# SwiGLU stages of a decoder layer: first group by plain products, weight sums one at a time, casts moved to ScalarE

**Profiler page.** The page is one execution under the profiler, slowest core; times in us unless marked ns, Lnnn a source line. Parts: engine busy times, 40 slices in busy tenths (PEclk is TensorE's granted clock), DMA queues, the critical chain, the costliest instruction groups (busy, mean ns, idle before and its releaser), DMA issues.

```text
span 1595.0 us, 28886 instructions
## 1 busy us (share of the span) xinstructions
PE 1507.1 (94%) x11119; PEld 1389.7 (87%) x11119; DVE 977.2 (61%) x2058; ACT 508.0 (32%) x1153; POOL 508.5 (32%) x559
## 2 busy tenths in 40 slices
PE   7999999999999998899977999999999999999998
PEld 7986799999996765687767999999999999999986
DVE  2008599999965664563574665556655466555676
ACT  4336523222145564361452212212222221222310
POOL 3620256322110002443265332433333333333420
PEclk9999999999999999799988999999999999999999
DMA  6210231222316015533001101211012120120212
GB/s 186 71 45 17 66 101 40 73 86 81 103 46 257 28 28 140 149 127 109 27 14 40 54 27 53 68 38 55 28 54 67 29 65 27 54 65 29 81 70 79
DMA packets 102071, 110.73 MB, mean 69 GB/s; under 512 B 16650, under 2 KB 89486, under 8 KB 101938
## 3 DMA queue, kind: packets, MB, share of 16 engines
q1 hardware_dynamic: 101298, 106.80, 21.4%
q0 software_dynamic: 640, 2.10, 0.4%
HBM read 88.82 MB, written 19.95 MB: 68 GB/s over the span
## 4 chain that ended last, share of the span: by engine, by line
PE 46%; DVE 8%; issue 3%; POOL 1%; ACT 1%; DMA 0%; DVEq 0%; ACTq 0%
PE bank L2049 21%; PE bank L2085 12%; PE bank L1666 5%; PE bank L2344 3%; DVE hidden L2225 1%; DVE gate_up L2174 1%; DVE gate_up L2171 1%; DVE weight_sum L2170 1%; DVE hidden_split L2237 1%; DVE hidden_split L2233 1%; PE bank L1167 1%; PE bank L2335 0%; PE bank L1170 0%; POOL x_sums L1830 0%; ACT weight_split L1962 0%
## 5 line engine op out<-in xcount | busy, mean ns | idle before, releaser
L2049 PE MATMUL bank<-x_split,weight_split 128*128 128x272 f32 (+1 forms) x2112 | 270.8, 287 | 24.5 <-ACT product L2104 12.5
L2049 PEld LDWEIGHTS bank<-x_split,weight_split 128*128 128x128 f32 x2112 | 264.7, 190 | 27.2 <-issue 17.0
L1966 POOL TENSOR_TENSOR weight_split<-gate_up,weight_split 128x512 fp32r<-128x512 f32 x132 | 174.9, 1329 | 327.8 <-ACT weight_split L1962 327.2
L2631 PE MATMUL bank<-w_split,xT_split 128*128 128x256 f32 (+1 forms) x1950 | 247.7, 284 | 3.7 <-POOL w_split L2864 2.0
L2631 PEld LDWEIGHTS bank<-w_split,xT_split 128*128 128x128 f32 (+1 forms) x1950 | 234.3, 187 | 8.3 <-issue 3.8
L2085 PE MATMUL bank<-hidden_split,weight_split 128*128 128x352 f32 x1296 | 211.6, 323 | 10.9 <-DVE y_acc L2303 9.7
L2085 PEld LDWEIGHTS bank<-hidden_split,weight_split 128*128 128x128 f32 x1296 | 207.6, 188 | 13.3 <-issue 13.3
L2049 PE MATMUL bank<-x_sums,weight_split 128*128 128x272 f32 (+1 forms) x1584 | 204.2, 288 | 8.7 <-POOL weight_split L1966 8.7
L2049 PEld LDWEIGHTS bank<-x_sums,weight_split 128*128 128x128 f32 x1584 | 199.8, 192 | 9.2 <-POOL weight_split L1966 9.2
L1962 ACT ACTIVATE weight_split<-gate_up 128x512 fp32r<-128x512 f32 x132 | 82.1, 631 | 375.2 <-DVE gate_up L2174 130.4
L2969 DVE TENSOR_SCALAR_CACHE_REDUCE chosen<-scores,level 128x384 uint8<-128x384 f32 (+2 forms) x198 | 174.3, 943 | 1.2
(11 more groups left out here) (347 smaller groups left out, 2065.4 us busy)
## 6 DMA issues: line engine op xcount, KB each, us to landing
w_unit<-in_w_in_dram SPq DMA_DIRECT2D x15, 1024.0 KB, 5.6
gate_up<-in_w_gate_dram SPq DMA_DIRECT2D x22, 512.0 KB, 3.7
gate_up<-in_w_up_dram SPq DMA_DIRECT2D x22, 512.0 KB, 3.8
down_weight<-in_w_down_dram SPq DMA_DIRECT2D x36, 256.0 KB, 2.7
scratch_dram<-feature_stage SPq DMA_DIRECT2D x36, 176.0 KB, 1.8
scores<-in_x_prompt_dram SPq DMA_DIRECT2D x8, 512.0 KB, 4.6
out_dram<-stage SPq DMA_DIRECT2D x32, 128.0 KB, 1.7
out_weight<-in_w_out_dram SPq DMA_DIRECT2D x16, 256.0 KB, 6.2
```

Of the source, the lines that this page charges most:

```text
L1966: pool.tensor_tensor(slot(e, 1), part_source(e), slot(e, 0).bitcast(F32), ALU.subtract).then_inc(slot_lo, 1)
L2049: mm = pe.matmul(PS[BANK_OF[j] + c][:, 0:CW[c]], slot(e, a)[:, k, :], XPARTS[j][:, b, k, CO[c]:CO[c] + CW[c]], start=(j in BEGINS and k == ...
L2631: mm = pe.matmul(out, tokens, w[:, b, k, :], start=((k, a, b) == terms[0]), stop=((k, a, b) == terms[-1]))
```

**Starting point.**

| | before |
|---|---|
| median of 3 runs | 1594.36 us (1591.87 to 1595.99) |
| profiled execution | 1596.7 us, span 1595.0 us |
| TensorE matmul busy | 1507.1 us (94%) |
| VectorE (DVE) busy | 977.2 us (61%) |
| ScalarE busy | 508.0 us (32%) |
| GpSimd busy | 508.5 us (32%) |
| mean granted TensorE clock | 0.984 |

**Reference program.**

```python
def block_output(x, h_m, h_a, w_out, ln1_g, ln1_b, w_gate, w_up, w_down, ln2_g, ln2_b):
    mix = jnp.concatenate([h_m, h_a], axis=-1).astype(x.dtype)
    x = layer_norm(ALPHA * x + mix @ w_out, ln1_g, ln1_b)
    ff = (jax.nn.silu(x @ w_gate) * (x @ w_up)) @ w_down
    return layer_norm(ALPHA * x + ff, ln2_g, ln2_b)
```

**Modification.** The first group's gate and up stages are made of eight plain block products each, in a new order over six banks, with four weight blocks each instead of seven. The token sums that the later groups need are made meanwhile, as wide operations by halves of the columns. DVE's weight sums are issued one at a time between other operations. The high parts of the SwiGLU results (`hidden_split`) are made by ScalarE, and DVE makes their low parts later. At the start of a gate or up stage ScalarE copies the first product ahead of the weight parts that follow. In the last stage TensorE begins with the products of the last group but one, for two tiles of tokens. Shown is the core of the diff; the counts of semaphores follow it.

```diff
-        parts = [(kind, g, j) for kind, g in stages for j in range(4 if kind == "down" else 7)]
+        parts = [(kind, g, j) for kind, g in stages for j in range(4 if kind == "down" or g == 0 else 7)]
...
+        FIRST_ORDER = {"gate": [(0, 0, 0), (0, 0, 1), (0, 1, 0), (0, 1, 1), (1, 0, 0), (1, 0, 1), (1, 1, 0), (1, 1, 1)],
+                       "up": [(0, 1, 0), (0, 1, 1), (0, 0, 0), (0, 0, 1), (1, 1, 0), (1, 1, 1), (1, 0, 0), (1, 0, 1)]}
+        FIRST_BANKS = (0, 1, 5, 2, 3, 4)
...
+            def highs_of(t):
+                for f, b, h, c in pieces_of(t):
+                    dve.wait_ge(nm["nput"], 2 * t + f + 1)
+                    dve.tensor_copy(b[:, 0, :, c], yh[:, 4 * f:4 * f + 4, h, c]).then_inc(x1_hi, 1)
...
+            for t in range(TILES - 2):
                 lows(t)
             low_part(pool, 0)
             low_part(pool, 1)
-            lows(TILES - 3)
+            lows(TILES - 2)
             low_part(pool, 2)
-            low_part(pool, 3)
-            low_part(pool, 4)
-            lows(TILES - 2)
-            low_part(pool, 5)
-            lows(TILES - 1)
+            lows(TILES - 1, 1)
+            for e in (3, 4, 5):
+                low_part(pool, e)
+            for s in range(3):
+                token_lows(s)
+            low_part(pool, 6)
+            low_part(pool, 7)
+            for s in range(3, 6):
+                token_lows(s)
+            low_part(pool, 8)
+            low_part(pool, 9)
+            token_lows(6)
+            low_part(pool, 10)
+            token_lows(7)
...
+        def token_sum(s):
+
+            b, b_raw = ((T3, T3_raw), (T2, T2_raw), (T4, T4_raw), (T1, T1_raw))[s % 3 if s < 6 else 3]
+            c = s // 3 if s < 6 else s - 6
+            return b, b_raw, slice(CO[c], CO[c] + CW[c])
...
+            def first_matrix(kind):
+                for idx, (m, h, c) in enumerate(FIRST_ORDER[kind]):
+                    no = 8 * (kind == "up") + idx
+                    pe.wait_ge(slot_lo, part_no[kind, 0, 2 * m + 1] + 1)
+                    if kind == "gate" and m == 0:
+                        pe.wait_ge(x1_lo, lows_before((3, 5, 7, TILES)[idx]))
+                    if no == 3:
+                        pe.wait_ge(added, 2 * TILES)
+                    if 6 <= no < 14:
+                        pe.wait_ge(silu_done, no - 6 + 1)
+                    elif no >= 14:
+                        pe.wait_ge(h_made, 2 * (no - 14) + 1)
+                    for f in range(2):
+                        x = ((B11, B12), (B21, B22))[f][h]
+                        e = part_no[kind, 0, 2 * m + f]
+                        for k in range(4):
+                            for a, b in PARTS:
+                                mm = pe.matmul(PS[FIRST_BANKS[no % 6]][:, 0:CW[c]], slot(e, a)[:, k, :],
+                                               x[:, b, k, CO[c]:CO[c] + CW[c]],
+                                               start=(f == 0 and k == 0 and (a, b) == PARTS[0]),
+                                               stop=(f == 1 and k == 3 and (a, b) == PARTS[-1]))
+                    mm.then_inc(product, 1)
+                    if no == 1:
+                        pe_x1(pe, 2 * LAST)
+                        pe_x1(pe, 2 * LAST + 1)
...
+                behind = stages[stages.index((kind, g)) - 1][0] != "down"
+                put_p1(act, n, 0)
+                if behind:
+                    more(e - 1)
+                put_p1(act, n, 1)
+                if kind == "gate" and g > 1:
+                    hidden_high(g - 1, 3)
                 more(e)
-                put_p1(act, n, 0)
-                put_p1(act, n, 1)
+                ahead = kind == "up" and g < GROUPS - 1 or kind == "gate" and g == GROUPS - 1
                 for j in range(1, 7):
-                    more(e + j)
+                    if j < 6 or not ahead:
+                        more(e + j)
+                    if kind == "up" and j in (2, 5, 6):
+                        hidden_high(g, {2: 0, 5: 1, 6: 2}[j])
                     if kind == "gate" and j != 2 and j != 3:
                         q = {1: 0, 4: 1, 5: 2, 6: 3}[j]
                         silu(act, g, q, 0)
                         silu(act, g, q, 1)
                     if n == 2 * GROUPS - 1 and j in (4, 6):
                         last_high((j - 4) // 2)
+                if g == GROUPS - 1 and kind == "up":
+                    hidden_high(g, 3)
+
+            def hidden_high(g, q):
+                m, h = PIECES[q]
+                if g == GROUPS - 1:
+                    act.wait_ge(product, product_no(2 * g + 1, 2, 1))
+                for c in range(2):
+                    cols = piece_cols(h, c)
+                    act.wait_ge(h_made, 16 * g + 4 * q + 2)
+                    act.activation((hs if g < GROUPS - 1 else hs_last)[:, m, 0, cols], sg[:, m, cols], ACT.Copy)\
+                        .then_inc(h_made, 1)
...
-        def weight_sums(dve, n):
+        def weight_sum(dve, n, s):
 
             e = part_no[("gate", "up")[n % 2], n // 2, 0]
-            for half in range(2):
-                dve.wait_ge(raw_in[half], 16 * (n + 1))
-            if n:
-                dve.wait_ge(slot_lo, part_no[("gate", "up")[(n - 1) % 2], (n - 1) // 2, 4] + 1)
-            s1 = s1_sum if n else s1_first
-            dve.tensor_tensor(s1, A21, A22, ALU.add).then_inc(summed, 1)
-            dve.tensor_tensor(A21, A11, A21, ALU.subtract).then_inc(summed, 1)
-            dve.wait_ge(slot_lo, e + 1)
-            dve.wait_ge(summed, summed_no(n, 3))
-            dve.tensor_tensor(A11, s1, A11, ALU.subtract).then_inc(summed, 1)
+            if s == 0:
+                for half in range(2):
+                    dve.wait_ge(raw_in[half], 16 * (n + 1))
+                if n > 2:
+                    dve.wait_ge(slot_lo, part_no[("gate", "up")[(n - 1) % 2], (n - 1) // 2, 4] + 1)
+                dve.tensor_tensor(s1_sum, A21, A22, ALU.add).then_inc(summed, 1)
+            elif s == 1:
+                dve.tensor_tensor(A21, A11, A21, ALU.subtract).then_inc(summed, 1)
+            else:
+                dve.wait_ge(slot_lo, e + 1)
+                dve.wait_ge(summed, summed_no(n, 3))
+                dve.tensor_tensor(A11, s1_sum, A11, ALU.subtract).then_inc(summed, 1)
...
-            def split_hidden(g, q):
+            def hidden_low(g, q):
                 m, h = PIECES[q]
                 dst = hs if g < GROUPS - 1 else hs_last
-                for c in range(2):
-                    cols = piece_cols(h, c)
-                    dve.wait_ge(h_made, 16 * g + 4 * q + c + 1)
-                    dve.tensor_copy(dst[:, m, 0, cols], sg[:, m, cols]).then_inc(h_made, 1)
                 for c in range(2):
                     cols = piece_cols(h, c)
                     dve.wait_ge(h_made, 16 * g + 4 * q + 2 + c + 1)
                     dve.tensor_tensor(dst[:, m, 1, cols], sg[:, m, cols], dst[:, m, 0, cols].bitcast(F32), ALU.subtract)\
                         .then_inc(h_lo2, 1)
...
+            def token_sums(c):
+                cols = slice(CO[c], CO[c] + CW[c])
+                lower, upper = yh[:, 0:4, :, cols], yh[:, 4:8, :, cols]
+                dve.tensor_tensor(T3_raw[:, :, cols], upper[:, :, 1], lower[:, :, 1], ALU.subtract).then_inc(t_sum, 1)
+                dve.wait_ge(t_sum, 3 * c + 1)
+                dve.tensor_tensor(T2_raw[:, :, cols], T3_raw[:, :, cols], lower[:, :, 0], ALU.add).then_inc(t_sum, 1)
+                dve.wait_ge(t_sum, 3 * c + 2)
+                dve.tensor_tensor(T4_raw[:, :, cols], upper[:, :, 0], T2_raw[:, :, cols], ALU.subtract).then_inc(t_sum, 1)
+
+            def first_hidden(idx):
+                m, h, c = FIRST_ORDER["up"][idx]
+                no, cols = 8 + idx, piece_cols(h, c)
+                dve.wait_ge(silu_done, 8)
+                dve.wait_ge(product, no + 1)
+                dve.tensor_tensor(sg[:, m, cols], sg[:, m, cols], PS[FIRST_BANKS[no % 6]][:, 0:CW[c]], ALU.mult)\
+                    .then_inc(h_made, 1)
+                dve.wait_ge(h_made, 2 * idx + 1)
+                dve.tensor_copy(hs[:, m, 0, cols], sg[:, m, cols]).then_inc(h_made, 1)
+                dve.wait_ge(h_made, 2 * idx + 2)
+                dve.tensor_tensor(hs[:, m, 1, cols], sg[:, m, cols], hs[:, m, 0, cols].bitcast(F32), ALU.subtract)\
+                    .then_inc(h_lo2, 1)
+
+            def first_group():
                 for c in range(2):
-                    cols = slice(CO[c], CO[c] + CW[c])
-                    dve.wait_ge(t_hi, 3 * len(SUMMED) + c + 1)
-                    dve.tensor_tensor(T4[:, 1, :, cols], T4_raw[:, :, cols], T4[:, 0, :, cols].bitcast(F32), ALU.subtract)\
-                        .then_inc(x1_lo, 1)
-                products_16(dve, 0, 1)
-                products_165(dve, 0, 1)
-                result(dve, 0, 1, 1)
-                result(dve, 0, 2, 1)
-                weight_sums(dve, 1)
-                result(dve, 0, 3, 0)
-                result(dve, 0, 3, 1)
-                last_weight_sum(dve, 1)
```

(210 more changed lines are left out.)

67 lines of the change are left out of this document (12 added, 55 removed).

**Effect.**

| | before | after |
|---|---|---|
| median | 1594.12 us (1591.87 to 1595.99, 4 runs) | 1549.15 us (1547.36 to 1549.39, 4 runs) |
| span of the profiled execution | 1595.0 us | 1547.5 us |
| mean granted TensorE clock | 0.984 | 0.991 |

The account below looks back on a forecast made before the run. TensorE was taken to set the time from about 810 us on. Four terms, 15 us first group, 10 down stages, 10 up to gate, 2 last stage, sum to 37: 1594.4 - 37 = 1557 us, range 1548 to 1570.

Parts of the forecast that it names:

- First group: Output projection's end to the second group's gate: plain products with no sums ahead start it near 867 us, saving about 15 us.
- the wait for the last tile: Start of the first group: TensorE waits some 3 us for the last tile's halves.
- Down stages: Eight down stages: weight sums spread over three products each fit in the slack of two banks, saving 10 us.
- From up to gate: Ten places with 12.1 us of TensorE waits: copy goes first and DVE is rid of the casts, saving 10 us.
- the second mean: From up to gate: DVE rid of the casts, credited jointly with the copy going first for 10 us.
- Last stage: Last stage: the 2.1 us wait for the last SwiGLU results is filled with other products, saving 2 us.
- The casts cost nothing on ScalarE: Casts moved from DVE to ScalarE: claimed to cost nothing, as ScalarE is mostly idle.
- The rival: First group: GpSimd's eight wide token lows starve products, 20 us longer; casts bring later waits back; 1614 us; slower chance 0.02.

**Why the prediction was right, and where its terms were off.**

The forecast was 1557 us, 37 us less; the kernel took 1549.15 us, 45.0 less, 1.2 us above the lower end of the range. The direction held, and the waits that were named went. But one of the four terms credited two means where one did the work, three were too small, and one was too large. The main cause of the gain is that TensorE hardly waits any more in the second half of the kernel: its listed waits from 760 us to the end fell from 46.2 to 6.2 us. By stretches this is 16.4 us in the first group, 23.0 us in the later ones and 3.9 us in the last stage.

- First group, forecast 15 us from plain block products. Measured 16.4 us: 55.6 us from the end of the output projection to the second group, against 72.0. With the plain group alone the stretch was also 55.6 us and the kernel took 1575.70 us, 19.0 less than before. The 5.8 us of extra matmuls were paid, and about 22 us of waits and slow clock went: the listed waits fell from 21.1 to 4.5 us, and the mean granted clock rose from 0.84 to 0.94. The start came 2.5 us behind the projection (forecast 2.9), the wait for the last tile was 2.0 us (forecast 3). The list names a weight part of GpSimd for that wait, but it ended at 821.70; DVE's low part of the last tile ended at 822.26, 0.1 us before TensorE went on. The plain group also took 1.2 us from the groups behind it, where one of ten waits for ScalarE's copy went with it; the forecast had no term for that.
- Down stages, forecast 10 us from spreading the weight sums. With the three sums put back in a row the kernel took 1557.39 us and its later groups 8.4 us more. The term was somewhat too large. It held that each sum fits in the slack of two banks, and the first did not quite: it took 1.16 us instead of 0.68 in all nine stages, and TensorE still waits about 0.2 us in each. It also counted eight waits, 9.7 us, where a ninth of 1.2 us stood.
- From up to gate, forecast 10 us from two means, the copy ahead of the weight parts and a DVE without the casts. The step that failed is the second mean. With DVE's old order and its casts put back, the copy still first, the kernel took 1549.48 us, no different. With the copy put back behind the weight parts it took 1555.33 us. The copy's place in ScalarE's queue does it alone; with the copy behind, DVE's relief brought the gap from 1.34 to 0.53 us, and with the copy first it adds nothing. The size was off as well: 13.3 us at nine places, the 21.7 us between the plain group alone and the whole change in the later groups less the 8.4 us of the sums. The forecast took 10 of 12.1 us of listed waits and gave no reason, while the real gap at a place was about 1.34 us instead of the listed 1.2, and the matmuls behind it lost some 0.07 us more.
- Last stage, forecast 2 us for a listed wait of 2.1. Measured 3.9 us: behind that wait the granted clock was 0.54 for 3.5 us, and with the wait the slow stretch went too. At full clock the work of that stretch would take about 3.5 x 0.54 = 1.9 us, an estimate that accounts for 1.6 us of the rest. The term left the clock out. The new order of the products is the cause that is left, not the casts: with the casts on DVE and the new order the stage still took 64.6 us.
- The casts cost nothing on ScalarE, as forecast: with them back on DVE the kernel took 1549.48 us, and ScalarE is 34% busy with them.
- The rival, GpSimd starving the first group, did not come true. Of its eight wide token lows six lie beside the 312 matmuls that run without a wait, the seventh crosses into the second group's gate and the eighth lies beside that gate; no wait is listed there either.
- Small slips in the sums: 336 matmuls at 14.60 us for 120 are 40.9 us and not 41.0, and 384 are 46.7. Nothing hangs on them.
- About 2 us of the 45 are of no step: the end of the output projection lies between 804.3 and 809.6 us in five traces of the same code, and the three stretches behind it add up to 43.2 us.

**What to carry to other kernels.**

When TensorE waits for one small copy, look first at what stands ahead of that copy in its engine's queue: with the copy moved none of these waits came back even when DVE, which the queue's other entries wait for, had its old load (1549.48 against 1549.15 us). Short operations in a row on an engine that also frees banks can hold the banks up: here three sums in a row cost 8.4 us more than one behind every third product. A saving of multiplications that needs sums ahead of it can be wrong for the first pass, where nothing is there to hide the sums: here 48 more matmuls made the first group 16.4 us shorter.

**What was not expected of the hardware.**

Some of DVE's operations stretch while GpSimd works. A weight sum of 128 x 512 took 0.68 us with GpSimd idle. In the down stage after the change, where the first sum met a low part of GpSimd, it took 1.16 us:

```profile
1088.15 1.29 POOL L1964 TENSOR_TENSOR weight_split<-gate_up,weight_split 128x512 fp32r<-128x512 f32 x1 [4.49 <-ACT weight_split L1960]
1088.40 0.52 DVE L2358 TENSOR_TENSOR y_acc<-y_acc,bank 128x352 f32<-128x352 f32 x1 [0.44 <-PE bank L2096]
1088.84 1.16 DVE L2202 TENSOR_TENSOR weight_sum<-gate_up 128x512 f32<-128x512 f32 x1
```

The third row starts inside the first, and a wait of TensorE of 0.18 us for the next addition follows at 1090.48. The second row lies inside the first too and is not longer for it: additions that read a bank took 0.52 us in this trace with GpSimd at work or idle. It is not the number of inputs alone: a cast, with one input, took 0.30 us with GpSimd idle and 2.23 us beside a wide low part:

```profile
841.91 7.36 POOL L1814 TENSOR_TENSOR x_sums<-x_sums_raw,x_sums 128x1024 fp32r<-128x1024 f32 x3
...
842.24 2.23 DVE L2286 CAST hidden_split<-hidden 128x272 fp32r<-128x272 f32 x1
...
850.26 0.30 DVE L2286 CAST hidden_split<-hidden 128x272 fp32r<-128x272 f32 x1
```

What the two engines share no run here shows.
